# Output projection of a two-layer encoder: three rounded products per step, or one product in full fp32

### What does this kernel compute?

```python
D_MODEL, SEQ, DEPTH, N_EXPERTS, EXPERT_FF = 1024, 512, 2, 16, 1024
for l in range(DEPTH):
    proj = x @ w_in[l]
    ...
    y_a = mla_attention(q_lat, kv_lat, k_rope, q_norm_g[l], w_uq[l], kv_norm_g[l], w_ukv[l], cos_a, sin_a)
    y_b = sc_b * depthwise_conv(sc_c * sc_h, sconv_w[l])
    y_c = conformer_conv(cf_a, cf_g, cconv_w[l], cconv_b[l], cnorm_g[l], cnorm_b[l])
    y_d = window_gqa(gq_q, gq_k, gq_v, sink[l], cos_d, sin_d)
    mix = jnp.concatenate([y_a, y_b, y_c, y_d], axis=-1) @ w_out[l]
    x = layer_norm(DEEPNORM_ALPHA * x + mix, ln1_g[l], ln1_b[l])
    moe = expert_choice_moe(x, w_router[l], b_router[l], w_gate[l], w_up[l], w_down[l])
    x = layer_norm(DEEPNORM_ALPHA * x + moe, ln2_g[l], ln2_b[l])
```

### What was edited?

The mix becomes one product of full fp32 for each step, with `w_out` read straight from the ring slots 8 to 11 and the mixed rows straight from `mix`. The splits of `w_out` and of the mixed rows are gone from ScalarE and VectorE; the last two rows of the mix (of attention A) are copied to `mix` by ScalarE. Slots 4, 5, 12, 13, 16 and 17 come free in the trunk, and `TURN` is put in an order that loads pieces into 4, 6, 14, 12 and 16 before the first product of the mix and into 0 at it.

```diff
-TURN = (6, 14, 0, 10, 12, 16, 18, 8, 4, 2)
+TURN = (4, 6, 14, 12, 16, 0, 18, 8, 10, 2)
...
-    order += [("piece", 0), ("wout", 0), ("piece", 1), ("piece", 2)]
-    order += [("piece", m) for m in range(3, PIECES)]
+    order += [("piece", 0), ("piece", 1), ("wout", 0)]
+    order += [("piece", m) for m in range(2, PIECES)]
...
-        return 0, FREED[{6: ("w", 7), 14: ("w", 8), 0: "attention", 2: "logits"}.get(slot, "mix")]
+        return 0, FREED[{4: ("w", 5), 6: ("w", 7), 14: ("w", 8), 12: ("w", 8), 16: ("w", 8), 0: "attention", 2: "logits"}.get(slot, "mix")]
...
+        wout = [ring[:, n].rearrange("p (c f) -> p c f", c=2) for n in OUT_RAW]
...
-                        if n == 2:
+                        if n == TURN.index(0):
                             sp.dma_start(ln1_gb, ln1[lay].partition_broadcast(P)).then_inc(ln1_in, 16)
...
                         for number, k in enumerate(MIX_ORDER):
-                            if t == 0 and n == 0 and k % 2 == 0:
-                                pe.wait_ge(wout_lo_ready, at(lay, 4, number // 2 + 1))
-                                if k != YA:
-                                    pe.wait_ge(split_ready, at(lay, 6, number + 2))
-                                if k == YA:
-                                    read_out(pe, ("YA", 0), lay)
-                                    read_out(pe, ("YA", 1), lay)
+                            if t == 0 and n == 0:
+                                if k % 2 == 0:
+                                    loaded(pe, lay, "wout", k // 2)
+                                if k == YC:
+                                    pe.wait_ge(yc_ready, at(lay, 2, 2))
+                                if k == YD:
+                                    read_out(pe, ("YD", NT - 1), lay)
+                                if k in (YB, YB + 1):
+                                    read_out(pe, ("in", SC_B + k - YB), lay)
+                                if k in (YA, YA + 1):
+                                    read_out(pe, ("YA", k - YA), lay)
                             rows, cols = slice(t * P, (t + 1) * P), slice(n * 512, (n + 1) * 512)
-                            hi, lo = (a[k // 2].rearrange("p (c f) -> p c f", c=2)[:, k % 2, cols]
-                                      for a in (wout_hi, wout_low))
-                            ins = mm(B(name)[:, :], mix_hi[:, k, rows], hi, start=(number == 0), stop=False)
+                            ins = mm(B(name)[:, :], mix[:, k, rows], wout[k // 2][:, k % 2, cols],
+                                     start=(number == 0), stop=(number == 7))
                             if t == 0 and n == 0 and number == 0:
                                 ins.then_inc(freed, 1)
-                            mm(B(name)[:, :], mix_hi[:, k, rows], lo, start=False, stop=False)
-                            ins = mm(B(name)[:, :], mix_lo[:, k, rows], hi, start=False, stop=(number == 7))
...
-                wout_lower(0)
                 d_norm(1)
...
-                wout_lower(1)
                 d_norm(2)
...
                 for i in range(NT * MLA_H):
                     if 3 <= i + 2 < NT * MLA_H:
                         a_max(i + 2)
                     a_norm(i)
-                    if i in (2, 7):
-                        wout_lower(2 + i // 7)
-                    if i in (4, 5, 8):
-                        mix_lower((4, 5, 8).index(i))
-                for j in range(2):
-                    mix_low(("YA", j), YA + j, 1 + j)
...
-                    if n < 2:
-                        wout_high(n)
                     d_turned(n, 2)
...
-                    if i in (0, 4):
-                        wout_high(2 + i // 4)
-                    if i == 1:
-                        ac.wait_ge(yc_ready, at(lay, 2, 2))
-                        mix_higher(0)
...
                     if i == 11:
-                        mix_high(("YA", 0), YA)
+                        copy_out(("YA", 0), mix[:, YA])
...
-                mix_high(("YA", 1), YA + 1)
+                copy_out(("YA", 1), mix[:, YA + 1])
```

More of the change, by code:

```diff
@@ L62 @@
 OUT_RAW = (8, 9, 10, 11)
-OUT_HI = (13, 5, 4, 12)
 P_SLOT, PT_SLOT, Q_SLOT, K_SLOT = 0, 1, 2, 3
@@ L199, in trunk @@
                 nc.sbuf_tensor("w_lo_last", [P, 3, SLOT], F32R) as w_lo_last, \
-                nc.sbuf_tensor("wout_lo", [P, X_HI_SLOT - IN_SLOTS, SLOT], F32R) as wout_lo, \
+                nc.sbuf_tensor("wout_raw", [P, X_HI_SLOT - IN_SLOTS, SLOT], F32R), \
                 nc.sbuf_tensor("x_hi", [P, KD, S], F32R) as x_hi, \
@@ L211, in trunk @@
         X = sb("X", [P, NT, D])
-        with nc.sbuf_tensor("x_lo", [P, KD, S], F32R) as x_lo, \
-                nc.sbuf_tensor("mix_lo", [P, 8, S], F32R) as mix_lo:
+        with nc.sbuf_tensor("x_lo", [P, KD, S], F32R) as x_lo:
             pass
@@ L218, in trunk @@
         slot_i = sb("slot_i", [P, PAIRS], I32)
-        x_hi_flat = x_hi[:].rearrange("p k s -> p (k s)")
         w_lo = [part[:, n] for part, size in ((w_lo_first, 4), (w_lo_middle, 2), (w_lo_last, 3)) for n in range(size)]
[L223 to L227, removed]
+        wout = [ring[:, n].rearrange("p (c f) -> p c f", c=2) for n in OUT_RAW]
         ident = cst[:, IDENT:IDENT + P]
@@ L321, in trunk @@
             sem(n) for n in ("x_hi_ready", "w_hi_ready", "w_lo0_ready", "w_lo_ready", "w_last_ready"))
-        wout_hi_ready, wout_lo_ready, mix_hi_ready, split_hi, split_ready = (
-            sem(n) for n in ("wout_hi_ready", "wout_lo_ready", "mix_hi_ready", "split_hi", "split_ready"))
         small_ready = sem("small_ready")
@@ L1074, in w_lower_last @@
                         .then_inc(w_last_ready, 1)
[L1076 to L1086, removed]
                 def short_conv():
@@ L1186, in _ @@
                 a_max(2)
[L1188 to L1192, removed]
                 for i in range(NT * MLA_H):
@@ L1464, in a_turned @@
                     act(pt_a[:, i % 4], B(("TA", i))[:, :], ACT.Copy).then_inc(freesem(("TA", i)), 1)
[L1466 to L1474, removed]
                 r = slice(NOPE, QK)
@@ L1503, in _ @@
                 nc.scalar.preload_act_table_set("exp_and_others")
-                def mix_higher(n):
-                    for k in MIX_ORDER[2 * n:2 * n + 2]:
-                        act(mix_hi[:, k], mix[:, k], ACT.Copy).then_inc(split_hi, 1)
                 for n in range(NT):
```

### What does the profiler show before the change?

How to read it: one execution, slowest core, us unless ns; L and a number is a source line. 1 busy time by engine, 2 the same in 40 slices (tenths; PEclk the granted TensorE clock), 3 DMA queues, 4 the chain that set the end, 5 groups by cost and what they waited for, 6 DMA issues and landing times.

```text
span 1542.8 us, 14749 instructions
## 1 busy us (share of the span) xinstructions
PE 1380.3 (89%) x6044; PEld 689.0 (45%) x6044; DVE 491.3 (32%) x895; ACT 300.1 (19%) x515; POOL 129.4 (8%) x104
## 2 busy tenths in 40 slices
PE   6999999699999998889789998987999999989883
PEld 5666568333333333323267564772333333323331
DVE  5773564501101110101359466443111101101105
ACT  2445450100000000000143546211000000000000
POOL 1420001000000000000153100000000000000003
PEclk9999899799999999999999999988999999999997
DMA  9200331979999999999950012347999999999992
GB/s 383 95 1 1 136 138 46 403 309 427 428 427 427 426 429 426 428 428 428 422 209 1 1 55 83 150 186 316 429 427 426 428 427 427 428 427 427 428 427 93
DMA packets 42626, 462.88 MB, mean 300 GB/s; under 512 B 6720, under 2 KB 7360, under 8 KB 14144
## 3 DMA queue, kind: packets, MB, share of 16 engines
q1 hardware_dynamic: 32832, 436.81, 67.2%
q0 software_dynamic: 4032, 14.68, 2.4%
q10 hardware_dynamic: 5696, 10.46, 1.9%
HBM read 451.45 MB, written 10.49 MB: 299 GB/s over the span
## 4 chain that ended last, share of the span: by engine, by line
PE 66%; DMA 17%; DVE 9%; issue 3%; ACT 2%; POOL 1%; SPq 0%; ACTq 0%; POOLq 0%; DVEq 0%
PE bank L817 20%; DMA ring<-w_moe 14%; PE bank L838 12%; PE bank L499 10%; PE bank L792 7%; PE bank L744 2%; PE bank L748 2%; PE bank L747 2%; PE bank L452 2%; PE bank L564 1%; PE bank L643 1%; DMA work<-x_rows,cur 1%; DVE X L1301 1%; PE bank L722 1%; DVE X L921 1%
## 5 line engine op out<-in xcount | busy, mean ns | idle before, releaser
L817 PE MATMUL bank<-ring,work 128*64 128x512 f32 x1600 | 355.1, 599 | 22.0 <-DMA ring<-w_moe 11.6
L817 PEld LDWEIGHTS bank<-ring,work 128*64 128x64 f32 x1600 | 132.9, 138 | 233.4 <-issue 197.8
L838 PE MATMUL bank<-ring,w_up 128*64 128x512 f32 x864 | 194.2, 596 | 20.1 <-DMA ring<-w_moe 9.8
L1301 DVE TENSOR_TENSOR X<-X,bank 128x512 f32<-128x512 f32 x128 | 87.8, 686 | 305.9 <-PE bank L792 305.7
L1287 DVE TENSOR_TENSOR work<-work,bank 128x512 f32<-128x512 f32 x32 | 22.0, 688 | 496.6 <-PE bank L817 495.6
L792 PE MATMUL bank<-work,cst 128*128 128x512 f32 x256 | 125.5, 620 | 13.1 <-ACT work L1587 11.2
L838 PEld LDWEIGHTS bank<-ring,w_up 128*64 128x64 f32 x864 | 66.4, 137 | 137.0 <-issue 116.7
L817 PE MATMUL bank<-work 128*64 128x512 f32 x448 | 99.8, 593 | 4.6 <-DMA work<-w_moe 3.1
L499 PE MATMUL bank<-x_hi,w_hi 128*128 128x512 f32 x288 | 78.5, 417 | 7.1 <-ACT x_hi L1352 5.7
L792 PEld LDWEIGHTS bank<-work,cst 128*128 128x128 f32 x256 | 40.7, 188 | 98.5 <-DVE X L1301 45.0
L1015 DVE SCALAR_TENSOR_TENSOR bank<-X,par,bank 128x512 f32<-128x512 f32 x120 | 79.9, 750 | 0.9 <-DVE ring L989 0.9
(11 more groups left out here) (189 smaller groups left out, 1497.0 us busy)
## 6 DMA issues: line engine op xcount, KB each, us to landing
ring<-w_moe SPq DMA_DIRECT2D x154, 2048.0 KB, 30.9
work<-w_moe SPq DMA_DIRECT2D x38, 2048.0 KB, 31.6
ring<-w_in SPq DMA_DIRECT2D x18, 1024.0 KB, 22.1
ring<-w_out SPq DMA_DIRECT2D x8, 1024.0 KB, 28.0
out<-X POOLq DMA_DIRECT2D x12, 512.0 KB, 6.2
X<-out ACTq DMA_DIRECT2D x2, 2048.0 KB, 8.6
work<-ln SPq DMA_DIRECT2D x4, 1024.0 KB, 21.1
x_rows<-X ACTq DMA_DIRECT2D x8, 512.0 KB, 2.7
```

Of the source, the lines that this page charges most:

```text
L817: ins = mm(B((kind, pair, n))[64 * e:64 * e + 64, :], xsT[:, k, 64 * e:64 * e + 64], w[:, e, n * 512:(n + 1) * 512], start=(k == 0), stop= ...
L838: ins = mm(B(("O", pair, n))[64 * e:64 * e + 64, :], hidT[:, k, 64 * e:64 * e + 64], w[:, i, e], start=(k == 0), stop=(k == KD - 1))
L1301: nc.vector.tensor_tensor(X[:, t, cols], X[:, t, cols], B(name)[:, :], ALU.add)\
```

### How long did it take before?

| | before |
|---|---|
| time, median of three runs (lowest, highest) | 1538.46 us (1537.68, 1541.5) |
| time of the profiled execution | 1545.75 us |
| its span in the profile | 1542.8 us |
| granted TensorE clock, mean | 0.967 |
| busy: PE, DVE, ACT | 1380.3, 491.3, 300.1 us |
| chain that ended last: PE, DMA, DVE | 66%, 17%, 9% |
| first product of the mix, layer 0 | 218.19 us |
| end of the last product of the mix, layer 0 | 268.7 us |
| first product of the experts, layer 0 | 311.98 us |

### What happened to the run time?

The edit cost 1.2% of the run time.

| | before | after |
|---|---|---|
| median of the runs | 1539.98 us | 1561.78 us |
| lowest, highest | 1537.68, 1547.66 us | 1556.31, 1561.86 us |
| ratio after / before, 95% interval | | 1.0122, 1.0101 to 1.0144 |
| span of the profiled execution | 1542.8 us | 1554.5 us |
| its granted TensorE clock | 0.967 | 0.970 |

The change makes the kernel slower by 1.2%, some 19 to 22 us. The two profiled executions stand only 11.7 us apart, because that of before is one of its slower executions and that of after the fastest of its four; so stages are compared between the profiles, and the sum between the times.

What follows compares the result with a forecast made beforehand. TensorE was taken to bound the kernel at the mix, its products following without a gap. 22 us for the mix, less 9 in attention A, plus 2 for slot 0 made +15 us: 1553 us, range 1541 to 1562.

Steps and rivals of the forecast that it cites:

- main term: At the mix, each step grows by about 0.17 us: 11 us for 64 steps, 22 us for two layers.
- Attention A: In attention A, where ScalarE and VectorE are full, partly with the splits, 4 us a layer come back.
- 1 us more of the clock: In the stretch before attention A's two, at clock 0.56 after a wait, an earlier VectorE may give back 1 us.
- other outcome: Attention A drops to TensorE's pace, clock kept: 10 to 12 us a layer, about 1535 us; faster by over 0.3%: 0.08.
- The early pieces: Before the first expert product, at 312 us, the six buy little: a ring full sooner starts nothing sooner.
- The turn between the layers: Next layer's input weights start some 10 us later through slot 0 and meet the store of X: 2 us added.

### Why was the prediction right in its direction and main term, and which of its terms were not?

**The main cause is the wider product.** The prediction said that the three rounded products of a step of the output projection (the mix, 64 steps a layer) are cheaper than one full fp32 product, 0.68 against 0.86 us, and put 11 us on each layer. It was so: the mix grew from 50.5 to 61.4 us in both layers, 2 x 10.9 us, with TensorE busy throughout and its granted clock at 1.00. With the product alone changed in the kernel before, the time was 1.0126 times that of before (1.0085 to 1.0167), some 19 us, as much as the whole change makes (1.0122); the other parts of the change gave back and lost about the same. The busy times mislead here: VectorE and ScalarE lost 26 and 20 us of work, but the 64 steps of a layer stand on TensorE's path one behind the other. One rounded product stands 0.229 us behind the last and a full fp32 one 0.86 us, so one of these costs 3.75 of the others, and replacing three is a loss of a quarter. The Trainium skill, "FP8 and Floating Point Precision", section "TensorE Precision Notes", says that true fp32 takes four passes through the array; the trace comes near that, at 3.75 times one rounded product.

**Attention A gave back less than forecast.** The prediction read TensorE's idle time in the attention before the mix as 4 us a layer to be had, and 1 us more of the clock. With the wider product in both kernels and the clock at 1.00 in both, the stage took 40.6 us in layer 0 with the splits and 37.9 us without; between the kernels before and after, it fell from 42.2 to 39.6 us in layer 1, at 0.96 in both. That is 2.6 us a layer, 5 us in all instead of 9. The step that failed is the size: the forecast put all of TensorE's idle time down to the splits, and took more of it than its rows show (3.3 us in two stretches of 10 us). With the splits gone TensorE still waits 1.2 us for VectorE's softmax scaling (3.3 us before), and its waits for ScalarE's copies and for VectorE's last product of head group B stay at 1.1 and 1.8 us. No run shows the 1 us for the clock either: the 1.8 us wait that stands ahead of the dip is the same with and without the splits. The profile of before shows 45.2 us for the stage in layer 0, 4.7 us more than the same code took at a clock of 1.00 in the kernel with the product alone changed, so that dip is no property of the splits. The prediction's other outcome, 10 to 12 us a layer and then about 1535 us, did not come, and its own terms, 1538.5 + 22 + 2 less 20 to 24 us, make that 1538 to 1542 us.

**The early pieces bought something that the prediction had left out.** It said that a ring of weight slots that is full sooner starts nothing sooner, as it was full before the first expert product anyway. But the chain to that product runs through a gather of the routed rows, and this gather met the end of the filling: it took 7.6 and 6.8 us in the two layers before, and 4.5 us in both after. The stretch from the mix to the experts fell from 43.3 to 39.7 us and from 42.2 to 40.1 us. With the old order of the ring put back it was 41.4 and 42.1 us, with gathers of 6.2 and 7.1 us, so some 2 us a layer belong to the ring. The failed step is a path that the prediction put at nothing: it looked at the weights alone and not at the gather that shares the DMA engines with them. In layer 1 of the kernel after, the gather is no longer what ends last: issued at 1073.7 us and landing 4.5 us later, it is done at 1078.2 us, and the five products whose results nobody reads, with which the kernel keeps TensorE busy meanwhile, end at 1078.9 us.

**The turn between the layers cost over four times what was forecast.** From the end of the experts of layer 0 to the input projection of layer 1, the prediction had seen that slot 0 of the ring, with the last piece of layer 0, holds back the next layer's input weights by some 10 us, so that they meet the store of the layer's output X, and priced that at 2 us. The weights were issued 13 us later (from 744.3 us before, from 757.6 us after). The store's last part took 15.8 us instead of 7.9 us, and TensorE waited 8.6 us for the constants behind it instead of 1.2 us; from the end of the experts to attention A of layer 1 the kernel lost 9.4 us. With the weight loads held until the constants were in, the wait was gone, the store's parts landed in 4.3 us instead of 13.4 us (medians), and the kernel took 1547.7 us, 1.0040 times the time before (1.0018 to 1.0062). The step that failed is again a size: the prediction named the meeting and put 2 us on it from no row, where the stores shared the engines with the loads to the end of both, and the constants and TensorE waited behind them. The delay of the weights by itself cost nothing: in the run that held them back, the turn took 178.6 us up to attention A of layer 1, against 179.6 us before and 188.9 us after. The Trainium skill, "DMA: Bandwidth & Descriptors", section "Issuing engines are not separate DMA queues", says that transfers from whatever issuing engine run on the same 16 DMA engines and interleave; the trace agrees, as the stores come from GpSimd's queue and the loads from SyncE's, and the stores took 13.4 us beside the loads and 4.3 us without them.

**The sum.** 22 for the product, 5 back in attention A, 4 to 6 back before the experts, and 9 lost at the turn make +20 to 22 us; measured were 1.0122 times 1540 us, +19 us (16 to 22), and +21.8 us between the medians. The forecast of +15 us, 1553 us, had the direction and the main term right and stood 9 us below the measured 1561.8 us, which lies 0.2 us inside the upper end of its range, 1562 us. That it came so near is in part luck: attention A gave 4 us less and the turn cost 7 us more than forecast, and the gain before the experts, which was not in the sum, took 4 to 6 us of that away. How much of the rest is the clock's dips is open: the profiles have the experts of layer 0 2.5 us shorter (441.0 to 438.5 us), and this goes with the clock in their first 4 us, which was 0.50 before and 1.00 after. With the old order of the ring put back into the kernel after they took 438.9 us at 1.00, so the ring's order does not decide this.

### What carries over to other kernels?

Price a change of number format by the distance between records on TensorE, not by the number of products: here three rounded products were a fifth cheaper than one full fp32 product (0.687 against 0.86 us), and their splits, which cost 2.6 us a layer, took back only a quarter of the 10.9 us that this saves. When loads are moved in a queue, look for the small transfer on the path that they will meet: a short gather gained 2 to 3 us from an idle queue, a store lost 8 us to a busy one, and holding back loads that nobody needed yet won 12.6 us. A buffer that is filled earlier is worth little by itself while what it holds was there in time anyway: here it paid only through the idle queue beside the gather, some 2 us a layer.

### What did the runs show of the hardware that was not expected?

The same kernel scatters by 0.7%, and the granted clock goes with it. Fifteen executions of the kernel before on one chip took 1538.3 to 1549.6 us; the two fastest had mean granted clocks of 0.970 and 0.972, the two slowest 0.964 and 0.965. In attention A the dip does not come every time. In layer 1 all five profiles of this case have one (a mean clock of 0.92 to 0.96 over the stage); in layer 0 only that of before has (0.89), and the other four ran at 1.00. The same 1.8 us wait of TensorE for VectorE stands ahead in all of them. Windows of 4 us there, in the kernel before (layer 0) and then in the kernel after (layer 0, layer 1), with the granted clock third from the right:

```profile
176.00:180.00 4.00, 4.00 (x16) 1.69 (x15) 2.76 (x8) 0.38 (x1) 0.00 (x0) 0.50 0.00 0
```

```profile
176.00:180.00 4.00, 3.59 (x26) 1.98 (x22) 2.65 (x8) 1.43 (x4) 0.00 (x0) 1.00 0.26 59
...
939.00:943.00 4.00, 2.65 (x4) 0.90 (x4) 1.82 (x6) 2.17 (x9) 0.00 (x0) 0.74 0.01 2
```

In the first, TensorE runs at 0.50, the lower of its two levels (1.2 of 2.4 GHz), and this stage took 4.7 us longer than the same code at 1.00; why the same wait is followed by a dip in one execution and by none in another is not known. A difference of 5 us in this kernel is therefore read only between stages at the same clock.
